# The Conformer mixer's tail: sums of tiles 2 and 3 placed beside the output products of tiles 0 and 1, inverse roots two tiles at a time

**Profile.** How to read it: one execution, slowest core, us unless ns; L and a number is a source line. 1 busy time by engine, 2 the same in 40 slices (tenths; PEclk the granted TensorE clock), 3 DMA queues, 4 the chain that set the end, 5 groups by cost and what they waited for, 6 DMA issues and landing times.

```text
span 3492.4 us, 46315 instructions; the slowest of 8 cores (3488.6 to 3492.4 us)
## 1 busy us (share of the span) xinstructions
PE 3338.8 (96%) x15812; PEld 1529.2 (44%) x15812; DVE 2090.2 (60%) x3101; ACT 980.0 (28%) x1542; POOL 217.8 (6%) x317
## 2 busy tenths in 40 slices
PE   7899999999999999999997799999999999999997
PEld 3444444444444444444464344444444444344442
DVE  5756644565658655655666555664785575366566
ACT  3323322211134321112336521112422222211113
POOL 1011110000000000000031000000001101000000
PEclk9999999999999999999976899999999999999998
DMA  9887986112226701221123012221669788522112
GB/s 188 163 141 130 159 147 113 29 33 37 49 37 109 121 16 34 49 49 25 25 35 63 13 37 37 49 49 19 119 120 166 132 137 144 84 49 37 25 25 97
DMA packets 80048, 269.46 MB, mean 77 GB/s; under 512 B 4688, under 2 KB 6864, under 8 KB 79824
## 3 DMA queue, kind: packets, MB, share of 16 engines
q0 software_dynamic: 68704, 247.49, 41.9%
q1 hardware_dynamic: 11120, 19.01, 1.8%
HBM read 505.57 MB, written 8.39 MB: 147 GB/s over the span
## 4 chain that ended last, share of the span: by engine, by line
PE 87%; DVE 5%; ACT 3%; issue 3%; DMA 1%; DVEq 0%; ACTq 0%; SPq 0%
PE bank L348 25%; PE bank L361 24%; PE bank L428 9%; PE bank L418 9%; PE bank L448 9%; PE bank L538 3%; PE bank L338 2%; PE bank L508 1%; ACT rsq L628 1%; PE bank L437 1%; DVE hTp L855 1%; DMA a_uT<-a_w_s 1%; PE bank L551 1%; PE bank L552 1%; DVE xT L862 1%
## 5 line engine op out<-in xcount | busy, mean ns | idle before, releaser
L862 DVE TENSOR_TENSOR xT<-bank,xT 128x512 f32<-128x512 f32 x1152 | 787.5, 690 | 485.6 <-PE bank L448 194.4
L361 PE MATMUL bank<-m_aT,ring 128*128 128x512 bf16 x4096 | 909.9, 380 | 5.3 <-DVE xT L862 4.9
L661 ACT ACTIVATE m_aT<-m_rl 128x512 bf16<-128x512 f32 x512 | 322.2, 630 | 1457.0 <-DVE m_rl L895 1457.0
L895 DVE SCALAR_TENSOR_TENSOR m_rl<-bank,m_rs 128x512 f32<-128x512 f32 x512 | 353.7, 691 | 538.5 <-PE bank L348 537.1
L361 PEld LDWEIGHTS bank<-m_aT,ring 128*128 128x128 bf16 x4096 | 400.9, 98 | 491.7 <-issue 15.3
L348 PE MATMUL bank<-m_hT,ring 128*128 128x512 bf16 x2048 | 454.5, 380 | 0.0
L348 PE MATMUL bank<-hTp,ring 128*128 128x512 bf16 x2048 | 452.5, 379 | 0.0
L428 PE MATMUL bank<-hTp,ring 128*128 128x512 bf16 x1536 | 360.8, 381 | 0.0
L418 PE MATMUL bank<-ring,hTp 128*128 128x512 bf16 x1536 | 342.5, 386 | 6.9 <-DVE hTp L855 4.6
L448 PE MATMUL bank<-a_uT,ring 128*128 128x512 bf16 x1536 | 334.2, 379 | 0.0
L348 PEld LDWEIGHTS bank<-m_hT,ring 128*128 128x128 bf16 x2048 | 200.9, 98 | 243.4 <-issue 3.5
(11 more groups left out here) (112 smaller groups left out, 1884.0 us busy)
## 6 DMA issues: line engine op xcount, KB each, us to landing
ring<-a_w_in POOLq DMA_DIRECT2D x96, 1024.0 KB, 14.2
ring<-m_w POOLq DMA_DIRECT2D x64, 1024.0 KB, 9.5
ring<-a_w_out POOLq DMA_DIRECT2D x64, 768.0 KB, 8.6
ring<-b_w_in POOLq DMA_DIRECT2D x8, 1024.0 KB, 9.4
ring<-b_w_out POOLq DMA_DIRECT2D x8, 1024.0 KB, 9.9
out<-xT SPq DMA_DIRECT2D x16, 512.0 KB, 4.5
xT<-x SPq DMA_DIRECT2D x6, 1024.0 KB, 64.1
ring<-c_w_in POOLq DMA_DIRECT2D x4, 1024.0 KB, 9.3
```

Of the source, the lines that this page charges most:

```text
L361: mm = pe.e.matmul(bk[:], lhsT=w[:, fc, dc * 128:(dc + 1) * 128], rhs=m_aT[i % 2][:, fc, :], start=(fc == 0), stop=(fc == 3))
L661: act.e.activation(out=m_aT[i % 2][:, fc, :], in_=m_rl[fc % 2][:], func=AF.Square).then_inc(*up("hidden", ("aT", l, i, fc)))
L862: dve.e.tensor_tensor(out=xs(dc, tt), in0=bank(use)[:], in1=xs(dc, tt), op=ALU.add).then_inc(*up("x_sum", ("x", dc, tt, v), ("drained", use)))
L895: dve.e.scalar_tensor_tensor(out=m_rl[fc % 2][:], in0=bank(("w1", l, i, fc))[:], scalar=0.0, in1=m_rstd[tt], op0=ALU.max, op1=ALU.mult).th ...
```

**Old kernel.**

- time, median of 3 runs: 3494.34 us
- the profiled execution's own time: 3493.85 us
- its span, slowest core: 3492.4 us (cores 3488.6 to 3492.4)
- busy share: TensorE, VectorE, ScalarE: 96%, 60%, 28%
- chain that ended last: TensorE, VectorE, ScalarE: 87%, 5%, 3%
- mean granted TensorE clock: 0.967
- tail: last product of the convolution to first product of the MLP's second half: 1858.88 to 2005.25 us

**Reference program.**

```python
def layernorm(x, g, b):
    mu = jnp.mean(xf, axis=-1, keepdims=True)
    var = jnp.mean(jnp.square(xf - mu), axis=-1, keepdims=True)
    y = (xf - mu) * lax.rsqrt(var + EPS)
    return (y * g + b)
...
def mixer_c(h, w_in, w_dw, b_dw, ln_g, ln_b, w_out):
    a, g = jnp.split(h @ w_in, 2, axis=-1)
    y = a * jax.nn.sigmoid(g)
    y = lax.conv_general_dilated(y, w_dw[:, None, :], ..., feature_group_count=C_WIDTH) + b_dw
    y = jax.nn.silu(layernorm(y, ln_g, ln_b))
    return y @ w_out
...
x = x + mixer_c(rmsnorm(x, norm_mix[2]), ...)
x = x + jnp.square(jax.nn.relu(rmsnorm(x, norm_mlp[2]) @ w1)) @ w2
```

**Modification.**

`back01` now takes the two banks of tile `tt + 2`'s sums and six banks of the output products; before the six products of each input chunk stand the two sums of tile `tt + 2`'s chunk, and the last two output groups follow with `back(tt, 6)`. The separate `moments` of TensorE is gone. ScalarE makes the statistics copies of tiles 2 and 3 among the Silu chunks of tiles 0 and 1, and takes the inverse roots of tiles 0 and 1 one after the other, then those of 2 and 3. The norm preparation of MLP tile 0 moves into the Silu chunks of tile 2, that of tile 1 and the first MLP unit into those of tile 3. VectorE makes two variances at a time, and adds products to the residual at other places. Arithmetic and stored data stay as they are.

```diff
@@ -562,23 +562,21 @@
 
         def back01(tt):
 
-            bks = [pe_take(pe, ("co", tt, dc)) for dc in range(KC)]
+            bm, bq = pe_take(pe, ("cm", tt + 2)), pe_take(pe, ("cq", tt + 2))
+            bks = [pe_take(pe, ("co", tt, dc)) for dc in range(6)]
             for kc in range(KC):
+                stat(bm, bq, tt + 2, kc)
                 pe.wait_ge(("z", tt, kc))
-                for dc in range(KC):
+                for dc in range(6):
                     pe.wait_ge(("w", "co", dc // 4))
                     w = w_slot(("co", dc // 4), 8)
                     mm = pe.e.matmul(bks[dc][:], lhsT=w[:, kc, dc % 4 * 128:(dc % 4 + 1) * 128], rhs=hTp[tt][:, kc, :], start=(kc == 0), stop=(kc == 7))
                     if kc == 7:
                         mm.then_inc(*up("banks", ("co", tt, dc)))
-
-        def moments(tt):
-            bm, bq = pe_take(pe, ("cm", tt)), pe_take(pe, ("cq", tt))
-            for dc in range(KC):
-                stat(bm, bq, tt, dc)
-
-        def back(tt):
-            for dc in range(KC):
+            back(tt, 6)
+
+        def back(tt, first=0):
+            for dc in range(first, KC):
                 bk = pe_take(pe, ("co", tt, dc))
                 pe.wait_ge(("z", tt, 7))
                 w = w_slot(("co", dc // 4), 8)
@@ -600,10 +598,8 @@
                 for tt in range(2):
                     stat(*held[tt], tt, dc - 2)
         back01(0)
-        moments(2)
         back01(1)
         pe_stat(pe, ("m", l, 0))
-        moments(3)
         pe_w1(pe, l, 0)
         back(2)
         pe_stat(pe, ("m", l, 1))
@@ -809,28 +805,32 @@
         glu(1)
         glu(2)
         glu(3)
-        for dc in range(KC + 1):
-            if dc < KC:
-                evict(dc)
+        for dc in range(KC):
+            evict(dc)
             if dc > 0:
-                for tt in range(2):
-                    stat(tt, dc - 1)
-        moments(0)
-        moments(1)
-        for tt in range(NT):
-            ln_inv(tt)
+                stat(0, dc - 1)
+                stat(1, dc - 1)
+        for tt in range(2):
+            stat(tt, 7)
+            moments(tt)
+        ln_inv(0)
+        ln_inv(1)
+        for tt in range(2):
             for dc in range(KC):
                 ln_chunk(tt, dc)
-                if tt in (1, 2):
-                    stat(tt + 1, dc)
-                if tt == 3 and dc == 3:
-                    act_prep(act, l, 1)
-            if tt in (1, 2):
-                moments(tt + 1)
-            if tt == 1:
+                stat(tt + 2, dc)
+            moments(tt + 2)
+        ln_inv(2)
+        ln_inv(3)
+        for dc in range(KC):
+            ln_chunk(2, dc)
+            if dc == 3:
                 act_prep(act, l, 0)
-            if tt == 2:
+        for dc in range(KC):
+            ln_chunk(3, dc)
+            if dc == 3:
                 act_w1(act, l, 0)
+                act_prep(act, l, 1)
         act_w1(act, l, 1)
 
     def act_program(e):
@@ -1104,7 +1104,8 @@
         def ln_head(tt):
             rs, tmp = c_rs[tt % 2], c_nr[0]
             dve.wait_ge(("mean", tt))
-            dve.wait_ge(("z", tt - 1, 6) if tt else None)
+            dve.wait_ge(("z", 1, 7) if tt > 1 else None)
+            dve.wait_ge(("var", tt - 1) if tt else None)
             dve.e.tensor_tensor(out=tmp[:], in0=c_mean[tt % 2][:], in1=c_mean[tt % 2][:], op=ALU.mult).then_inc(*up("var", ("mm", tt)))
             dve.wait_ge(("mm", tt))
             dve.e.tensor_tensor(out=rs, in0=rs, in1=tmp[:], op=ALU.subtract).then_inc(*up("var", ("var", tt)))
@@ -1113,7 +1114,7 @@
             nr = c_nr[dc % 2]
             dve.wait_ge(("acc", dc))
             dve.wait_ge(("mean", tt))
-            dve.wait_ge(("var", tt))
+            dve.wait_ge(("var", tt | 1))
             dve.wait_ge(("z", tt, dc - 2) if dc > 1 else ("z", tt - 1, dc + 6) if tt else None)
             dve.e.scalar_tensor_tensor(out=nr[:], in0=c_acc(dc, tt), scalar=pv[:, bd + dc:bd + dc + 1], in1=c_mean[tt % 2][:],
                                        op0=ALU.add, op1=ALU.subtract).then_inc(*up("cent", ("cent", tt, dc)))
@@ -1145,16 +1146,18 @@
                 spread(dc + 2, 2)
                 spread(dc + 2, 3)
         for tt in range(NT):
-            ln_head(tt)
+            if tt in (0, 2):
+                ln_head(tt)
+                ln_head(tt + 1)
             for dc in range(KC):
                 ln_chunk(tt, dc)
-                if tt in (1, 3) and dc == 3:
+                if tt == 3 and dc == 3:
+                    dve_w1(dve, l, 0)
+                if tt and dc == (3 if tt == 3 else 1):
                     back(tt - 1)
             if tt == 1:
                 dve_prep(dve, l, 0)
-                back(1)
             if tt == 2:
-                dve_w1(dve, l, 0)
                 dve_prep(dve, l, 1)
         dve_w1(dve, l, 1)
         back(3)
```

**After the run.** New time over old: 0.9932, so faster.

The changed kernel takes 3470.56 us where the one before took 3494.45 us beside it: a ratio of 0.9932, with a 95% interval from 0.991 to 0.9955. It is faster, by 24 us.

What follows compares the result with a forecast made beforehand. The tail was taken as bound by a chain across ScalarE, VectorE and TensorE: 37 us gained, part given back (66 us instead of 54), so 25 us less, 1 us added back for seams: 3470 us, range 3460 to 3483.

Steps and rivals of the forecast that it cites:

- The price of the overlap: ScalarE, z chunks of tiles 0 and 1: a chunk with its two statistics copies takes 1.93 us, setting both tiles' pace.
- the adds: Tile 1's steps: some 3 us of waiting for VectorE's adds, as banks are taken at once.
- 37 us earlier: All output products of tiles 0 and 1 and all sums end near 1914 us instead of 1951.35.
- What is given back: From the end of those products and sums to the tail's end: 66 us instead of 54, ending near 1980.
- The few microseconds of waiting for banks: Behind the end of those products and sums: a few us of waiting for banks, counted within the 66 us.
- the walk: Wait-by-wait count through the tail: first z chunk near 1873, tile 0 done near 1894, tile 1 near 1914, end near 1980.
- The clock: Tail's granted clock 0.77 stretches PE's work; as a rival in the experiments, clock alone gives 3480 us or less; no chance given.
- The way to a slower kernel: Tile-2 and tile-3 z chunks, behind norm preparations and adds, hold PE 40 us instead of 14: about 3497 us.

**Why the prediction was right.**

The forecast was 3470 us, within 3460 to 3483; 3470.56 us were measured. The mechanism was right for the larger part. That the sum came within a microsecond is in part luck: one term had no price of its own, and others were off and made up for each other.

- **Main cause.** The sums of tiles 2 and 3 no longer hold up TensorE after the output products of tiles 0 and 1. The tail went from 146.37 to 122.39 us. With the sums put back behind the products, and ScalarE's copies and VectorE's adds with them, but the inverse roots still two tiles at a time and the norm preparations where the change has them, it grew from 122.39 to 139.56 us, and all 17.2 us appeared before the end of those products and sums (73.41 us instead of 56.05). In that stretch ScalarE stood for 13.40 us, its buffers full, until TensorE came to tile 3's sums. A kernel with the sums as before, and two inverse roots in a row (a double root) for tiles 0 and 1 alone, has nearly the same tail, 138.73 us. So the overlap is worth 17 of the 24 us, in the company of the double roots. In the kernel before, the stretch that made it possible is the one in which TensorE followed ScalarE's copies: 25.18 us long, TensorE busy for 11.58 of them, at a granted clock of 0.62.
- **The price of the overlap** was read from a chunk with its two statistics copies, 1.93 us instead of 1.46 for a plain one (1876.89 to 1878.35 before). It stayed 1.92 (1877.03 to 1878.95), and the adds held ScalarE for 2.28 us in tile 1 where 3 were taken. All products of tiles 0 and 1 and all sums were to be done 37 us earlier; counted from the tail's start it was 92.47 - 56.05 = 36.4 us. The prediction laid all of it to the sums. With the sums put back 19.1 us of it remain (73.41 us instead of 92.47), and behind that point 12.2 us are given back as well: tile 2's chunks had moved there from ahead of it.
- **What is given back** was put at 12 us (66 instead of 54) and measured 66.34 - 53.90 = 12.4. It is mostly one wait: TensorE stands for 10.29 us until ScalarE has the squares for the first MLP norm, because roots, tile 1's adds and four chunks come first; there the prediction had 14 us. The 4.02 us of that norm's sums, which the prediction doesn't name, also moved behind the end of the products and sums. The few microseconds of waiting for banks didn't come: tile 2's products ran through, 8.75 us for the first half and 7.07 for the second. So the 12 us came out, and their parts didn't.
- **The term that the walk had inside it and didn't price** is the double root. The prediction has tile 1's chunks follow tile 0's without a root between them. With inverse roots one tile at a time in the changed kernel the tail took 9.4 us more; with the double root of tiles 0 and 1 alone in the kernel before it took 7.6 us less, 4.3 of them by a shorter chain of chunks. So of the 24 us the overlap has 14.5 (without double roots) to 17.2 (with them), and the rest, 7 to 9, goes with the double roots. The new places of the norm preparations weren't tried alone and may have a part in either.
- **The clock isn't the cause.** With products of zeros in TensorE's waits for the sums of tiles 2 and 3 in the kernel before, at a granted clock of 0.91 in the tail, 7.2 us went away, not 24. In the changed kernel the clock was 0.84, and 15.82 and 15.66 us for the products of tiles 2 and 3, against 13.97 at 2.4 GHz throughout, show that it still pays such a price. Nor is the overlap's 17 us the clock: with the sums put back the output products of tiles 0 and 1 took 15.44 and 15.59 us, 3.1 more than twice 13.97, and in the changed kernel the first two steps of six products lost 2.1 us (2.76 and 2.22 instead of 1.46). That leaves the clock about 1 us of the 17, an estimate from these durations.
- **The way to a slower kernel**, 40 us of waiting behind the preparations instead of 14, didn't open: TensorE waited 10.29 us there, and then 2.05 and 2.15 us for the chunks of tiles 2 and 3, 14.5 together; the kernel before has two waits of 2.15 us in that part.

ScalarE loads its function tables anew between Silu and the Ln and Exp of the roots: the tail has 8 such loads instead of 10, and 12 in the changed kernel with inverse roots one tile at a time. The Trainium skill ("ScalarE: Activation LUTs", Table sets: the hidden batching unit) advises to do all functions of one table set before switching, which is what the double root does; the traces agree, by the loads and the 9.4 us that single roots cost. The same page of the Trainium skill (What ACT_TABLE_LOAD costs) puts a switch at some 1.28 us for the load and 1.38 us for a drain, 2.66 in all. The load's 1.28 us are in the rows of this case; the drain isn't: with single roots the copy ended at 1910.01 us, the load began at 1910.03, and the next function at 1911.33, so a switch took 1.32 us. Here the measurement decides. What made a single root cost 4.9 us was two such switches, Ln and Exp, and the hand-over to VectorE and back.

How the 17 us would split between the sums of tile 2 and those of tile 3 wasn't tried on the chip, and remains open.

**What to carry to other kernels.**

Where one engine makes operands one by one and another turns each into a short product, look for long products that depend on the same stream of steps and put the two into one loop: the short ones then cost the maker's longer step (1.93 us instead of 1.46 here) and no stretch of their own. Count what moves behind the new end as well: here 36.4 us were gained up to that end and 12.4 given back behind it, as the next work found its own operands not yet made. Such a split depends on where one cuts, so judge a part by the whole tail: with the sums put back it was 17.2 us longer, and the 12 us behind the cut stayed. A walk over three engines with the durations of the old rows, wait by wait, came within a microsecond of the time, in part by luck, and of the tail's end within three; the share of each part it couldn't tell, and runs with one part undone could.

**What the runs showed of the hardware.**

TensorE's clock at the start of a long run of products is a term of its own. The same 64 output products took 13.97 us at 2.4 GHz throughout (in the kernel before tile 2's, at a granted clock of 1.00). They took 16.89 us at 0.82 in the kernel before, behind 19.53 us of short sums and waits at 0.72 (1889.75 to 1909.28), and 15.82 us at 0.89 in the kernel after, behind 23.39 us with 11.04 of products at 0.78 (1916.40 to 1939.79). The stretch just ahead doesn't settle it: in the kernel after, tile 3's products took 15.66 us at 0.89, though the 11.79 us before them had 1.00; behind the same wait of 2.15 us they took 15.66 us in the kernel before too, and 13.97 with inverse roots one tile at a time. Products of zeros in the waits of the kernel before, with nothing else moved, made the tail 7.2 us shorter. When only the double root of tiles 0 and 1 was put into the kernel before, nearly half of the gain (3.5 of 7.6 us) came by the clock and not by the chain, which wasn't foreseen. So changes of a few microseconds in such a tail can't be told from the clock without reading the products' own durations.
